# One 2 MB load of gate/up weights an expert in place of two of 1 MB

## The chip, the cores and the metric

The kernel runs on one core of a Trainium2 chip. The metric is the device time of one execution in microseconds (us). Five engines work beside each other, each in the order of its own program: TensorE (PE, with its weight loads shown apart as PEld), VectorE (DVE), ScalarE (ACT), GpSimd (POOL) and SyncE (SP). SP and POOL issue the transfers (DMA); sixteen DMA engines of the core carry them out. Engines wait for each other by semaphores.

## What is computed

One layer of a decoder over 1088 tokens (1024 of a prompt, 64 of samples): a mixing stage (gated linear attention beside a convolution), then a mixture of experts, then a per-layer embedding and the final norm. The change touches the mixture of experts alone: 32 experts in 4 groups, of which each token takes the top 2 of its best group.

```python
def hier_moe(x, w_grp, b_grp, w_er, b_er, w_gate, w_up, w_down):
    grp_logits = xf @ w_grp.astype(jnp.float32) + b_grp.astype(jnp.float32)
    g_sel = jnp.argmax(grp_logits, axis=-1)
    ...
    top_v, top_i = lax.top_k(sel_logits, TOP_K)
    top_w = jax.nn.softmax(top_v, axis=-1) * g_w
    ...
    for gi in range(N_GROUPS):
        hg = jax.nn.silu(jnp.einsum('nd,edf->nef', x, w_gate[gi])) * jnp.einsum('nd,edf->nef', x, w_up[gi])
        y = y + jnp.einsum('nef,efd->nd', hg * combine[:, gi, :, None], w_down[gi])
    return y
```

D_MODEL is 1024 and an expert's inner width is 256, so an expert's gate and up weights are 1024 x 512 float32 (2 MB) and its down weights 256 x 1024 float32 (1 MB).

## The kernel before, in words

The mixture of experts runs as a chain of slots. A slot is one expert with up to 128 tokens; an expert that more tokens chose gets further slots at the end ("extra" slots, five in this run, so 37 in all). Slot t uses buffers of number s, which is t modulo 2.

What each engine does for a slot, in its program's order:

- PE, `expert(t, s)`: `gate_up(t)` multiplies the slot's tokens with gate and up weights (24 matmuls, L2224, each float32 weight as two float16 parts), `turn_xg(t + 1)` transposes the next slot's tokens (8, L2211), `down(t - 1)` multiplies the slot before with its down weights (8 matmuls, L2242), `turn_h(t)` (2, L2231).
- ACT: `silu(t)` (L1149), `xgT_out(t + 1)` (L1145), then `split_gu(t + 2, s, q)` for q = 0 and 1 (L1141: the float16 high part of a quarter of the gate/up weights), `y_half(t - 1)` (L1155), and `split_gu` for q = 2 and 3.
- DVE: `glu(t)` (L1715), `xgT_out(t + 1)` (L1691), `split_gu(t + 2, s, q)` for q = 0 and 1 (L1687: the low part), `hT_out(t)` (L1719), `y_half(t - 1)` (L1725), `split_gu` for q = 2 and 3. Each low part raises `ws_lo`.
- POOL: `scatter(t)` (L809) writes a slot's results to DRAM, row by row at listed places, as soon as both `y_half` are done; `gather` (L805) behind it fetches the tokens of a later slot. In steady state the gather that follows a slot's `turn_xg` fetches the tokens that PE turns two slots later, into the buffer that this `turn_xg` has freed.
- SP: `expert_io` issues `load_gu(t + 4)` (L628) and then `load_dn(t + 2)` (L634). `load_gu` sends two transfers of 1 MB, each half of the eight 128-row chunks: the first waits until the two first quarters of the buffer's former weights have been split (`ws_lo`), the second until all four have. `load_dn` waits for the matmuls of `down` that read the buffer before (`y_ps`).

SP's transfers and POOL's go through two queues, the page's q1 (hardware_dynamic) and q0 (software_dynamic). In DRAM a partition's gate/up weights of one expert are 16 KB in one run, so half of them are a run of 8 KB; down weights are a run of 8 KB a partition, a token's row is 4 KB.

Of the kernel before, what the change touches and what calls it, by code (L numbers as in the profile page):

```python
# [16 lines left out]
KC = D // P  # L17
# [34 lines left out]
QS = 4  # L52
# [79 lines left out]
def landed(t, s):  # L132

    return 8 * (t - s) + 16
# [7 lines left out]
def late(n, k):  # L142

    return not isinstance(n, int) or n >= k
# [13 lines left out]
def bass_decoder_step(nc, a, o):  # L158

    with ExitStack() as ctx:  # L160
# [3 lines left out]
        def at(start, *shape):  # L164

            n = int(np.prod(shape))
            v = arena[:, start:start + n]
            if len(shape) == 2:
                v = v.rearrange("p (a b) -> p a b", b=shape[1])
            elif len(shape) == 3:  # L170
                v = v.rearrange("p (a b c) -> p a b c", b=shape[1], c=shape[2])
            return v
# [10 lines left out]
        def sem(name):  # L183
            return ctx.enter_context(nc.semaphore(name))
# [30 lines left out]
        h = at(R2, NT, D)  # L215
# [37 lines left out]
        wgu = [at(w, KC, 2 * FF) for w in (R3, R4)]  # L253
# [180 lines left out]
        idw_rdy = sem("idw_rdy")  # L434
        passed = sem("passed")
        xg_in = [sem(f"xg_in{s}") for s in range(2)]
        gu_in = [[sem(f"gu_in{s}{h}") for h in range(2)] for s in range(2)]
        dn_in = [sem(f"dn_in{s}") for s in range(2)]
        ws_hi = sem("ws_hi")
        ws_lo = sem("ws_lo")  # L440
# [63 lines left out]
        def _(sp):  # L504
# [116 lines left out]


            def load_gu(t, s, e):
                for q in range(2):
                    if late(t, 2):
                        sp.wait_ge(ws_lo, QS * (t - 2) + QS // 2 * (q + 1))
                    half = slice(KC // 2 * q, KC // 2 * (q + 1))
                    sp.dma_start(wgu[s][:, half], a["w_gu"][bass.ds(e, 1), :, half].rearrange("a p k f -> (a p) k f")  # L628
                                 ).then_inc(gu_in[s][q], 16)

            def load_dn(t, s, e):
                if late(t, 2):
# [2 lines left out]

            sp.wait_ge(og_rdy, NT)
            load_gu(0, 0, 0)
            load_dn(0, 0, 0)
            xn2_store(NT - 1, 0)
            sp.wait_ge(lg_ps, NT)  # L640
            load_gu(1, 1, 1)
            sp.wait_ge(catT_c, 2 * NT)
            load_dn(1, 1, 1)
# [6 lines left out]
            for n in range(NT - 3):  # L650
                sp.dma_start(pT[n], a["pT"][n]).then_inc(pT_in, 16)
            load_gu(2, 0, 2)
            load_gu(3, 1, 3)

# [209 lines left out]
        def _(act):  # L864
# [270 lines left out]
            warm(ACT.Silu, 2)  # L1135

            def split_gu(t, s, q):
                if q % (QS // 2) == 0:
                    act.wait_ge(gu_in[s][q // (QS // 2)], landed(t, s))
                part = slice(QK * q, QK * (q + 1))  # L1140
                act.activation(wsp[s][0][:, part], wgu[s][:, part], ACT.Copy).then_inc(ws_hi, 1)  # L1141

# [14 lines left out]
            def expert(t, s):  # L1157
                silu(t, s)
                xgT_out(t + 1, 1 - s)
                split_gu(t + 2, s, 0)  # L1160
                split_gu(t + 2, s, 1)
                if late(t, 1):
                    y_half(t - 1, 1 - s)
                split_gu(t + 2, s, 2)
                split_gu(t + 2, s, 3)
# [1223 lines left out]
```

## Time and profile before

| | us |
|---|---|
| median of three runs | 1014.2 |
| the three runs | 1009.64, 1014.2, 1014.34 |
| the profiled execution | 1009.94 |
| its span | 1008.1 |
| of it, the slots of the mixture of experts | from 491 to 870 |

The profile is of one execution. The busy table counts the work of each engine, the tenths in 40 slices (25.2 us each) show when, and the chain that ended last follows the time back from the last instruction. In a timeline row the first number is the start in us from the span's start and the second the duration; where rows are merged, the duration runs from the first start to the last end. "SPq" is a transfer's issue on SP. The rows of "to landing" give the time from a transfer's issue to its last byte.

### The profile page before, as it was taken

The page shows a single profiled execution, that of the slowest core. Times are in us where ns is not written, and L with a number is a line of the kernel's source. Part 1 is how long each engine was busy: PE and PEld are TensorE (multiplying, and loading weights), DVE is VectorE, ACT ScalarE, POOL GpSimd, SP SyncE. Part 2 cuts the span into 40 slices and gives each one's busy share as a digit, 9 for nine tenths or more (in the row PEclk, how much of TensorE's full clock was granted, in tenths as well). Part 3 has the DMA queues.
Part 4 walks back from the last instruction along what each step waited for, and adds up shares of the span by engine and source line. Part 5 has one row for each costly group of instructions (what it writes and reads, how often), then busy time and mean ns, then how long its engine had stood idle before and what let it go on. Part 6 is the DMA issues. An engine that isn't in the chain of part 4 may idle for free.

```text
span 1008.1 us, 13887 instructions
## 1 busy us (share of the span) xinstructions
PE 919.8 (91%) x4855; PEld 495.8 (49%) x4855; DVE 705.1 (70%) x846; ACT 489.7 (49%) x774; POOL 203.4 (20%) x197
## 2 busy tenths in 40 slices
PE   3999889999997889993299999999999999999995
PEld 2666545555554445552144555544444445445442
DVE  6689987898856644436867677676767667457774
ACT  5533043343437533324056556565556546446775
POOL 3000184990000211110111222212121223100000
PEclk9999989999999899996599999999999999999998
DMA  8346191001005222218579999999999987722421
GB/s 287 110 140 176 25 62 43 1 1 43 1 1 170 95 84 84 83 58 334 191 268 392 391 379 339 344 380 363 372 357 356 356 295 288 274 85 70 159 105 63
DMA packets 57444, 192.17 MB, mean 191 GB/s; under 512 B 19820, under 2 KB 25656, under 8 KB 42680
## 3 DMA queue, kind: packets, MB, share of 16 engines
q1 hardware_dynamic: 46104, 172.62, 49.2%
q0 software_dynamic: 11296, 18.98, 5.2%
q8 instruction: 27, 0.44, 0.2%
q14 instruction: 17, 0.14, 0.0%
HBM read 182.47 MB, written 31.10 MB: 212 GB/s over the span
## 4 chain that ended last, share of the span: by engine, by line
PE 67%; DVE 16%; DMA 8%; issue 5%; ACT 3%; POOL 1%; SPq 0%; DVEq 0%; POOLq 0%; ACTq 0%
PE psum L2224 14%; PE psum L2242 9%; PE psum L1909 9%; PE psum L2300 8%; PE psum L2114 8%; DVE arena L1333 7%; DMA arena<-xn,ids 6%; PE psum L2211 4%; PE psum L2290 3%; PE psum L2176 2%; DVE arena L1359 1%; PE psum L1869 1%; PE psum L1940 1%; DMA arena<-in_x 1%; PE psum L2167 1%
## 5 line engine op out<-in xcount | busy, mean ns | idle before, releaser
L2224 PE MATMUL psum<-arena 128*128 128x512 f16 x888 | 201.0, 383 | 4.4 <-DVE arena L1691 4.4
L1687 DVE TENSOR_TENSOR arena<-arena 128x1024 f16<-128x1024 f32 x148 | 174.3, 1218 | 2.6 <-ACT arena L1141 2.6
L1333 DVE SCALAR_TENSOR_TENSOR arena<-arena,wc 128x1024 f32<-128x1024 f32 x120 | 164.9, 1374 | 3.3
L1141 ACT ACTIVATE arena<-arena 128x1024 f16<-128x1024 f32 x148 | 147.2, 1048 | 0.0
L2224 PEld LDWEIGHTS psum<-arena 128*128 128x128 f16 x888 | 87.5, 99 | 104.0 <-DVE arena L1691 5.0
L2242 PE MATMUL psum<-arena 128*128 128x512 f32 x296 | 133.2, 593 | 1.2 <-DVE arena L1725 1.2
L1909 PE MATMUL psum<-arena 128*128 128x512 f16 x504 | 115.2, 386 | 0.0
L1869 PE MATMUL psum<-arena 128*128 128x384 f16 (+1 forms) x576 | 91.3, 321 | 0.8 <-DVE arena L1299 0.8
L2114 PE MATMUL psum<-arena 128*128 128x512 f16 x384 | 88.8, 389 | 3.1 <-DVE arena L1511 1.6
L2300 PE MATMUL psum<-arena 128*128 128x512 f16 x384 | 84.3, 379 | 0.0
L809 POOL DMA_INDIRECT yrows<-arena,idy x31 | 35.1, 1131 | 238.7 <-DVE arena L1725 231.1
L2242 PEld LDWEIGHTS psum<-arena 128*128 128x128 f32 x296 | 53.4, 190 | 54.6 <-issue 54.5
L1909 PEld LDWEIGHTS psum<-arena 128*128 128x128 f16 x504 | 48.8, 99 | 60.1 <-issue 7.1
L1691 DVE TENSOR_TENSOR arena<-psum,arena 128x1024 f16<-128x1024 f32 x37 | 45.3, 1224 | 40.5 <-ACT arena L1145 40.5
L1869 PEld LDWEIGHTS psum<-arena 128*128 128x128 f16 x576 | 56.8, 99 | 33.8 <-issue 2.9
L1149 ACT ACTIVATE arena<-psum 128x256 f32<-128x256 f32 x37 | 14.2, 384 | 120.7 <-PE psum L2224 120.7
L2114 PEld LDWEIGHTS psum<-arena 128*128 128x128 f16 x384 | 38.4, 102 | 47.6 <-issue 5.9
L1715 DVE TENSOR_TENSOR arena<-arena,psum 128x256 f32<-128x256 f32 x37 | 15.6, 421 | 63.1 <-ACT arena L1149 63.1
L2300 PEld LDWEIGHTS psum<-arena 128*128 128x128 f16 x384 | 37.6, 98 | 43.9 <-issue 0.6
L2211 PE MATMUL psum<-cst,arena 128*128 128x128 f32 x368 | 49.2, 278 | 9.2 <-DMA arena<-xn,ids 9.2
L1145 ACT ACTIVATE arena<-psum 128x1024 f16<-128x1024 f32 x37 | 37.8, 1022 | 37.3 <-PE psum L2211 37.3
L2211 PEld LDWEIGHTS psum<-cst,arena 128*128 128x128 f32 x368 | 42.9, 143 | 21.4 <-DMA arena<-xn,ids 14.6
(300 smaller groups left out, 1167.6 us busy)
## 6 DMA issues: line engine op xcount, KB each, us to landing
arena<-in_w_gu SPq DMA_DIRECT2D x74, 1024.0 KB, 8.8
arena<-in_w_dn SPq DMA_DIRECT2D x37, 1024.0 KB, 7.0
arena<-yrows SPq DMA_DIRECT2D x18, 512.0 KB, 4.7
side<-in_w_tok SPq DMA_DIRECT2D x16, 388.0 KB, 3.6
arena<-in_x SPq DMA_DIRECT2D x9, 512.0 KB, 4.7
xn<-arena SPq DMA_DIRECT2D x9, 512.0 KB, 2.9
out_y<-arena SPq DMA_DIRECT2D x9, 512.0 KB, 3.0
arena<-in_w_cv SPq DMA_DIRECT2D x4, 1024.0 KB, 7.4
```

The source lines that it names most:

```text
L1141: act.activation(wsp[s][0][:, part], wgu[s][:, part], ACT.Copy).then_inc(ws_hi, 1)
L1145: act.activation(xgT[s][0], psum[:, 0:2, :].rearrange("p a (b c) -> p (a b) c", c=P), ACT.Copy).then_inc(xgT_a, 1)
L1333: dve.scalar_tensor_tensor(acc, src, w[:, k:k + 1], acc, ALU.mult, ALU.add).then_inc(conv, 1)
L1687: dve.tensor_tensor(wsp[s][1][:, part], wgu[s][:, part], wsp[s][0][:, part], ALU.subtract).then_inc(ws_lo, 1)
L1691: dve.tensor_tensor(xgT[s][1], psum[:, 0:2, :].rearrange("p a (b c) -> p (a b) c", c=P), xgT[s][0], ALU.subtract).then_inc(xgT_v, 1)
L1869: x = pe.matmul(psum[:, 2 * b + part, 0:WIDE[b]], wcv[c % 2][w][:, k, col:col + P], xnT[m][:, k, b * BLK:b * BLK + WIDE[b]], start=k + w + ...
L1909: x = pe.matmul(out, xnT[w][:, k, bass.ds(n * P, P)], wtok[m][:, k, col:col + width], start=k + w + m == 0, stop=k == KC - 1 and w == 1)
L2114: x = pe.matmul(psum[:, 2 * j + half, :], catT[j][w][:, k, :], wout[m][:, k, half * 512:(half + 1) * 512], start=k + w + m == 0, stop=k == ...
L2211: x = pe.transpose(psum[:, k // 4, (k % 4) * P:(k % 4 + 1) * P], src[:, k * P:(k + 1) * P], ident)
L2224: x = pe.matmul(psum[:, 2 + s, :], xgT[s][w][:, k, :], wsp[s][m][:, k, :], start=k + w + m == 0, stop=k == KC - 1 and w == 1)
L2242: x = pe.matmul(psum[:, 6 + half, :], hT[:, k, :], wdn[s][:, k, half * 512:(half + 1) * 512], start=k == 0, stop=k == FC - 1)
L2300: x = pe.matmul(psum[:, 2 + 4 * j + half, :], x3T[j][w][:, k, :], wgate[k][m][:, 0, half * 512:(half + 1) * 512], start=k + w + m == 0, st ...
```

## The change

The two transfers of `load_gu` become one of 2 MB with one semaphore a buffer. It waits for all four quarters of the buffer's former weights, as the second half did; on ACT the first quarter of `split_gu` waits for the whole transfer, and the third no longer waits for a transfer of its own.

```diff
@@ -434,7 +434,7 @@
-        gu_in = [[sem(f"gu_in{s}{h}") for h in range(2)] for s in range(2)]
+        gu_in = [sem(f"gu_in{s}") for s in range(2)]
@@ -621,12 +621,9 @@
             def load_gu(t, s, e):
-                for q in range(2):
-                    if late(t, 2):
-                        sp.wait_ge(ws_lo, QS * (t - 2) + QS // 2 * (q + 1))
-                    half = slice(KC // 2 * q, KC // 2 * (q + 1))
-                    sp.dma_start(wgu[s][:, half], a["w_gu"][bass.ds(e, 1), :, half].rearrange("a p k f -> (a p) k f")
-                                 ).then_inc(gu_in[s][q], 16)
+                if late(t, 2):
+                    sp.wait_ge(ws_lo, QS * (t - 1))
+                sp.dma_start(wgu[s], a["w_gu"][bass.ds(e, 1)].rearrange("a p k f -> (a p) k f")).then_inc(gu_in[s], 16)
@@ -1135,8 +1132,8 @@
             def split_gu(t, s, q):
-                if q % (QS // 2) == 0:
-                    act.wait_ge(gu_in[s][q // (QS // 2)], landed(t, s))
+                if q == 0:
+                    act.wait_ge(gu_in[s], landed(t, s))
                 part = slice(QK * q, QK * (q + 1))
                 act.activation(wsp[s][0][:, part], wgu[s][:, part], ACT.Copy).then_inc(ws_hi, 1)
```

On SP, in the loop over slots (one slot of the two in the loop's body), before (`in_w_gu` and `in_w_dn` are the gate/up and the down weights in DRAM, `arena` the buffer in SBUF; sizes are partitions x float32 numbers):

```order
L628 ISA [waits ws_lo]
L628 DMA arena<-in_w_gu 128x2048
L626 REGISTER_ALU
L628 ISA [waits ws_lo]
L628 DMA arena<-in_w_gu 128x2048
L633 REGISTER_ALU
L634 ISA [waits y_ps]
L634 DMA arena<-in_w_dn 128x2048
```

and with the change, whose lines from L626 on stand three lower:

```order
L626 ISA [waits ws_lo]
L626 DMA arena<-in_w_gu 128x4096
L630 REGISTER_ALU
L631 ISA [waits y_ps]
L631 DMA arena<-in_w_dn 128x2048
```

One transfer of 4096 numbers a partition stands where two of 2048 stood, at the place of the second.

On ACT, one slot of the loop, before (`gu_in00` and `gu_in01` are the two halves of buffer 0):

```order
L1149 ACTIVATE arena<-psum 128x256 [waits gu_ps]
L1144 REGISTER_ALU
L1145 ACTIVATE arena<-psum 128x1024 [waits xgT_ps]
L1139 ISA
L1141 ACTIVATE arena<-arena 128x1024 [waits gu_in00]
L1141 ACTIVATE arena<-arena 128x1024
...
L1155 ACTIVATE arena<-psum 128x512 [waits y_out1]
L1141 ACTIVATE arena<-arena 128x1024 [waits gu_in01]
L1141 ACTIVATE arena<-arena 128x1024
```

and with the change:

```order
L1146 ACTIVATE arena<-psum 128x256 [waits gu_ps]
L1141 REGISTER_ALU
L1142 ACTIVATE arena<-psum 128x1024 [waits xgT_ps]
L1136 ISA
L1138 ACTIVATE arena<-arena 128x1024 [waits gu_in0]
L1138 ACTIVATE arena<-arena 128x1024
...
L1152 ACTIVATE arena<-psum 128x512 [waits y_out1]
L1138 ACTIVATE arena<-arena 128x1024 x2
```

No work changes its place on ACT; the wait ahead of the third quarter is gone, and the one ahead of the first is for the whole transfer.

## Rows read from the trace of the kernel before

**Rows 1.** The page: DMA share and rate in 40 slices of 25.2 us.

```profile
DMA  8346191001005222218579999999999987722421
GB/s 287 110 140 176 25 62 43 1 1 43 1 1 170 95 84 84 83 58 334 191 268 392 391 379 339 344 380 363 372 357 356 356 295 288 274 85 70 159 105 63
```

**Rows 2.** The chain that ended last, 525 to 870 us: start, duration, what.

```profile
599.65 5.18 PE psum L2224 x24
...
701.83 11.11 DMA arena<-xn,ids
```

**Rows 3.** Busy time, clock, DMA share and rate of three stretches.

```profile
core 0: us, PE busy (x) PEld busy (x) DVE busy (x) ACT busy (x) POOL busy (x), PEclk, DMA share, GB/s
525.00:603.00 78.00, 78.00 (x339) 39.56 (x338) 57.09 (x65) 46.28 (x56) 17.22 (x17) 1.00 1.00 382
603.00:642.00 39.00, 39.00 (x171) 19.82 (x170) 28.62 (x33) 23.14 (x28) 9.49 (x9) 1.00 0.93 342
...
671.00:805.00 134.00, 131.49 (x566) 65.48 (x564) 93.63 (x106) 76.24 (x93) 29.16 (x28) 1.00 0.97 362
```

**Rows 4.** Timeline around one slot, 599.4 to 614.5 us: SP, POOL, PE, ACT, DVE.

```profile
599.60 0.34 SPq L634 DMA_DIRECT2D arena<-in_w_dn  x1
600.76 3.53 SPq L628 DMA_DIRECT2D arena<-in_w_gu  x2
...
612.12 1.11 POOL L809 DMA_INDIRECT yrows<-arena,idy  x1 [7.27 <-DVE arena L1725]
613.54 1.01 POOL L805 DMA_INDIRECT arena<-xn,ids  x1 [0.31 <-issue]
...
604.67 1.04 PE L2211 MATMUL psum<-cst,arena 128*128 128x128 f32 x8
...
606.66 2.00 ACT L1141 ACTIVATE arena<-arena 128x1024 f16<-128x1024 f32 x2
...
611.14 2.35 DVE L1687 TENSOR_TENSOR arena<-arena 128x1024 f16<-128x1024 f32 x2
```

**Rows 5.** Gathers (L805): first one; 525–600 (8); 603–640 (4); 642–670 (3).

```profile
DMA to landing us min/median/max: 4.8/4.8/4.8
DMA to landing us min/median/max: 8.3/8.9/10.6
DMA to landing us min/median/max: 7.0/7.4/7.7
DMA to landing us min/median/max: 9.4/9.8/10.3
```

**Rows 6.** Gathers 671–803 (14), and who waited; the five from 823 on.

```profile
  PEld psum L2211: 7.2, 10
  PE psum L2211: 2.4, 5
...
DMA to landing us min/median/max: 9.9/11.1/11.7
DMA to landing us min/median/max: 3.2/6.4/6.9
```

**Rows 7.** Gate/up transfers (L628), issue to landing: 603–640 (8), 671–803 (27).

```profile
DMA to landing us min/median/max: 6.9/7.4/8.7
DMA to landing us min/median/max: 9.4/12.8/14.1
```

**Rows 8.** The page: packets by size, packets by queue, issues of weights.

```profile
DMA packets 57444, 192.17 MB, mean 191 GB/s; under 512 B 19820, under 2 KB 25656, under 8 KB 42680
...
q1 hardware_dynamic: 46104, 172.62, 49.2%
q0 software_dynamic: 11296, 18.98, 5.2%
...
arena<-in_w_gu SPq DMA_DIRECT2D x74, 1024.0 KB, 8.8
arena<-in_w_dn SPq DMA_DIRECT2D x37, 1024.0 KB, 7.0
```

## The prediction, made before the changed kernel ran

> **What bounds the kernel now.** I read the 40 slices first, to find where transfers matter at all. From slice 21 on, for 14 slices, the DMA engines are busy nine tenths of the time or more, at 274 to 392 GB/s [rows 1]. That is the chain of expert slots, and the change touches nothing else. Then I read the chain that ended last inside this stretch [rows 2]. Up to about 671 us it consists of PE's own matmuls; after that its longest pieces are gathers of 11 us. So two limits stand close together, and the table by stretch says how close [rows 3]: from 525 to 642 PE never idles (78.00 of 78.00 us, 39.00 of 39.00), and from 671 to 805 it idles 2.5 us of 134, at full clock throughout, while the DMA engines are 93 to 100% busy.
>
> Next the timeline of a slot [rows 4]. A slot takes 9.71 us (SP issues the next load of down weights 9.71 us after the one at 599.60). PE's transpose `turn_xg` starts at 604.67, and the gather for the slot after next is issued at 613.54, 8.87 us later. It stands so late because POOL first issues the scatter (612.12), which waits for DVE's copy of the results. The transpose that needs this gather comes two slots after 604.67. If a gather takes L us from issue to landing, two slots therefore take at least 8.9 + L, and a slot takes the larger of 9.71 and (8.9 + L)/2. The bound changes hands at L = 10.5.
>
> The landings fit this. In the stretches up to 670 the medians are 8.9, 7.4 and 9.8 us [rows 5], under the 10.5. From 671 on the median is 11.1 and PE waits for gathers, 7.2 us as seen on its weight loads and 2.4 on its matmuls [rows 6]. The formula gives (8.9 + 11.1)/2 = 10.0 us a slot there. **The margin is thus 0.7 to 3.1 us of gather time in one half of the chain, and nothing in the other.** Whatever makes gathers slower is paid there.
>
> **What the change moves.** It takes one issue a slot from SP. SP has three issues of 0.34 us in 9.71 us [rows 4], so one less is worth nothing. The whole transfer leaves where the second half left, 3.2 us after the first (3.53 less an issue of 0.34, [rows 4]). Three costs follow.
>
> *The later landing.* In the quiet stretch a half lands 7.4 us after its issue [rows 7], and ACT needs the first half for the next but one slot. A transfer issued at 603.95 that lands with today's second half, 7.4 us later, is there at 611.4; ACT's split with it starts two slots after 606.66 less the slot already passed, at 616.4 [rows 4]. That leaves 5.0 us, and it costs nothing. In the loaded stretch landings take 12.8 us, up to 14.1 [rows 7]. Then the whole is there at 616.8 to 618.1, against a split that starts a little later than 616.4 because slots are longer (two of 10.0 in place of 9.71: 617.0). So the split is late by 0 to 1 us there. DVE's copy stands behind the splits and the scatter and gather behind the copy, so this can lengthen two slots by up to 1 us: at most 0.5 x 14 = 7 us, and I take 0, the median's value.
>
> *Transfers left without work.* The DMA engines would lose time if the queue ran empty in the 3.2 us. The load of down weights that goes ahead at 599.60 hides it: with its median of 7.0 us [rows 8] it lands at 606.6, 2.7 us after the whole gate/up load is issued. So 0; if that cover were gone, the queue would stand empty for up to 3.2 us a slot.
>
> *The size of a packet.* This is the term that decides. 74 + 37 weight transfers and four others of 1 MB, of 128 rows each, are 14,720 rows of 8 KB; the page has 57,444 - 42,680 = 14,764 packets of 8 KB or more [rows 8]. So a row of 8 KB travels as one packet. With the change a row of gate/up weights is 16 KB in one run, and I expect one packet of twice the length. The gathers go through the other queue: 11,296 packets for 76 gathers and scatters (37 slots' scatters, 39 gathers), about 149 each, or nine on each of 16 DMA engines [rows 8]. The first gather, ahead of the loop's loads, lands in 4.8 us; beside weights they take 7.4 to 11.1 [rows 5, 6]. An 8 KB packet takes one DMA engine 8192 B / (382 GB/s / 16) = 0.34 us [rows 3]. Nine of them are 3.1 us and eighteen (the scatter ahead has nine packets too) 6.2, so gathers should take 7.9 to 11.0 if every packet of POOL's lets one of SP's go first. That is nearly what they take.
>
> The Trainium skill, "DMA: Bandwidth & Descriptors", section "Queues, rings and completion order", says that each DMA engine takes turns between its queues and changes only at the end of a packet. By that rule the term below is right, and without it the term is 0; the spread of 4.8 to 11.1 us agrees with the rule.
>
> The price of the longer packet: a load has eight packets of 16 KB on each DMA engine (128 rows by 16), each holding the other queue up 0.34 us longer. If each holds up one packet of POOL's, L grows by 8 x 0.34 = 2.8 us. The ends: 0, if gathers only meet down weights or an empty queue, and 6.2 if all eighteen packets of scatter and gather meet a long one, which takes more long packets than one load has. I take 2.8, since the whole load is now issued at the very time of the gather.
>
> **The sum.** With L + 2.8:
> - 525–600, 8 gathers at 8.9: (8.9 + 11.7)/2 = 10.3, 0.6 more a slot: 4.8 us.
> - 603–640, 4 at 7.4: (8.9 + 10.2)/2 = 9.55, under 9.71: 0.
> - 642–670, 3 at 9.8: 10.75, 1.0 more: 3.1 us.
> - 671–803, 14 at 11.1: on top, 11.4 against 10.0, 1.4 x 14 = 19.6. But part of the 11.1 is a queue that has filled up (loads that land in 12.8 us, not 7.4), and it drains when slots get longer. Starting from 9.8, the stretch before, gives 10.75, 0.7 x 14 = 9.8. I take the middle, 14.7.
> - The five extra slots: gathers land in 6.4 us [rows 6] and 2.8 more is about at the bound: 1 us, 0 to 3.
>
> Together 23.6 us. On the profiled execution (1009.94, of which 1.8 lies outside the span) this is 1033.5. The three runs before stand at 1009.64, 1014.2 and 1014.34; a run after may be like the one or the other, so I add the sum to their middle, 1012: **1036 us**. If L grows by half as much (1.4) the same steps give about 8 us, with 4.5 about 45: 1020 to 1057 for this case.
>
> **Rivals.**
> 1. *Nothing happens.* The 16 KB row is cut into packets no longer than today's, or the queue's turns don't hang on the packet's size. Then only the later issue remains, worth 0 to 7 us: 1012 to 1019, most likely 1014. For it: nothing in the profile shows a packet of over 8 KB on SP's queue. Against it: rows of 8 KB are not cut.
> 2. *Faster.* From 671 on the transfers are behind (landings grow to 14.1 us), so fewer and longer packets could move the same bytes in less time. If handling packets and transfers costs the DMA engines enough that this stretch falls back to PE's 9.71 us a slot, it gains (10.0 - 9.71) x 14 = 4 us and nothing elsewhere, as PE is never idle there: 1006 on the profiled execution, 1008 on the runs' middle, 1004 to 1009. The point from which it decides is a gather of 10.5 us: under it, PE sets the pace. Against it: the DMA engines' 0.97 at 362 GB/s leaves little to gain [rows 3], and gathers would have to get shorter while the packets ahead of them get longer. The Trainium skill, "DMA: Bandwidth & Descriptors", section "Anatomy of one DMA — SWDGE (gpsimd) path", puts a transfer at about 2.0 us plus its bytes over 436 GB/s; by that an estimate for two of 1 MB in series is 8.8 us and for one of 2 MB 6.8. No row here shows that fixed part, since transfers overlap.
> 3. *The load becomes late.* The loop of load and split takes over: issue, landing, ACT's split at its start to DVE's fourth low part, 613.5 - 606.7 = 6.8 us later [rows 4], next issue. Two slots take at least landing + 7; at 14.1 this is 10.55 a slot against 10.0, 0.55 x 14 = 8 us: 1020. It needs the worst landing in every slot, and drains as slots get longer. I count it with the forecast's low end.
>
> **How the numbers follow.** Longer packets that hold up the gathers, with rival 3 beside them: 0.66, at 1036, of which under a tenth lies above 1056. No effect: 0.23. Faster: 0.11. A change within 0.5% of 1014.2, or 5 us, is about what a measurement of this kernel cannot tell from none, and rival 1 lies there. The range takes in rival 1 from 1010 and leaves out rival 2 and the top of the forecast's own: 1010 to 1056. The forecast's own range is 1020 to 1057.
>
> **What would show it.** Right: gather medians of 10 to 13 us in all stretches but 603–640, PE waiting for gathers before 671 as well, and some 4,700 packets fewer on SP's queue (37 x 128) with as many bytes. If the packets are fewer and the gathers are not longer, the turns are not by packet. If the packets are as many, rival 1 holds. If gate/up landings end ACT's waits, rival 3. If DMA share falls while PE waits, the cover of the second term is gone.

## The result, and the profile after

The changed kernel takes 1026.3 us in the median of four runs (1020.55 to 1030.83) against 1012.5 of the kernel before in four (1009.64 to 1014.34). The ratio is 1.0136, with a 95% interval from 1.0077 to 1.0195: slower by 13.8 us, where 24 were forecast; 1026.3 lies in the forecast's own range of 1020 to 1057. The profiled execution took 1020.55 us, its span is 1018.7.

The page of the changed kernel, in the order of the rows shown of before [rows 1, 8] (lines from L626 on stand three lower):

```profile
DMA  8345271010013332146689998999999988721421
GB/s 289 106 154 158 42 44 43 1 42 1 1 45 125 113 103 66 69 186 247 236 320 382 337 349 311 348 346 342 349 336 356 343 292 318 262 92 62 159 110 62
DMA packets 52116, 192.17 MB, mean 189 GB/s; under 512 B 19228, under 2 KB 25064, under 8 KB 42088
...
q1 hardware_dynamic: 40776, 172.61, 48.7%
q0 software_dynamic: 11296, 18.98, 5.3%
...
arena<-in_w_gu SPq DMA_DIRECT2D x37, 2048.0 KB, 10.2
arena<-in_w_dn SPq DMA_DIRECT2D x37, 1024.0 KB, 7.5
```

SP's queue carries the same bytes in 46,104 - 40,776 = 5,328 packets less. The packets of 8 KB or more were 14,764 and are 52,116 - 42,088 = 10,028: 4,736 less, or 37 loads x 128 rows. The rest are small: those under 512 B fell from 19,820 to 19,228, by 592, or 37 x 16, and those go with the number of transfers. So a row of 16 KB does travel as one packet.

The chain that ended last, in the same stretch as [rows 2] and a little beyond it (start, duration, what; three of its longest pieces):

```profile
530.25 12.07 DMA arena<-xn,ids
551.30 13.18 DMA arena<-xn,ids
...
653.95 13.27 DMA arena<-xn,ids
```

Before, the first gather among the 25 longest pieces of the chain stood at 681.50 us; now gathers stand among them from the first slots on, and for up to 14 us each. Busy time by stretch (the columns of [rows 3]), and who waited for a gather from 525 to 820 us (us in total, times, longest):

```profile
525.00:603.00 78.00, 73.92 (x317) 36.44 (x317) 54.66 (x62) 43.36 (x53) 15.91 (x15) 1.00 0.95 361
603.00:642.00 39.00, 37.19 (x161) 18.85 (x160) 26.59 (x32) 22.70 (x28) 8.29 (x8) 1.00 0.89 329
...
671.00:805.00 134.00, 125.25 (x541) 62.41 (x540) 90.87 (x103) 72.63 (x89) 27.70 (x26) 1.00 0.93 344
```

```profile
PEld psum L2208 <- DMA arena<-xn,ids: 24.9, 16, 2.6
PE psum L2208 <- DMA arena<-xn,ids: 17.0, 15, 2.1
```

The same rows of the kernel before:

```profile
PEld psum L2211 <- DMA arena<-xn,ids: 7.8, 12, 1.2
PE psum L2211 <- DMA arena<-xn,ids: 2.4, 5, 0.7
```

PE's matmuls stand still for gathers 17.0 us where it was 2.4, a difference of 14.6. That is near the size of the whole loss. PE's clock is 1.00 in both. The gathers' landings, after, in the stretches 525–600 (7), 603–640 (4), 642–670 (3) and 671–815 (14), to be read beside [rows 5, 6]:

```profile
DMA to landing us min/median/max: 8.7/12.1/13.3
DMA to landing us min/median/max: 8.0/8.6/10.3
DMA to landing us min/median/max: 9.8/11.9/13.3
DMA to landing us min/median/max: 10.1/11.5/14.4
```

To size the stretches, the starts of PE's `turn_xg` for slots 3, 18 and 32, before and then after:

```profile
526.85 1.04 PE L2211 MATMUL psum<-cst,arena 128*128 128x128 f32 x8
672.62 1.04 PE L2211 MATMUL psum<-cst,arena 128*128 128x128 f32 x8
812.97 1.04 PE L2211 MATMUL psum<-cst,arena 128*128 128x128 f32 x8
```

```profile
521.38 1.04 PE L2208 MATMUL psum<-cst,arena 128*128 128x128 f32 x8
677.03 1.04 PE L2208 MATMUL psum<-cst,arena 128*128 128x128 f32 x8
823.50 1.09 PE L2208 MATMUL psum<-cst,arena 128*128 128x128 f32 x8
```

Slots 3 to 18 took 145.8 us and take 155.7 (+9.9); slots 18 to 32 took 140.4 and take 146.5 (+6.1). Together this is 16.0 us. The two profiled executions differ by 10.6 us only, mostly because the first slot's `turn_xg` starts at 490.52 us after and at 495.55 before. That start lies between 490.5 and 497.1 us in all the profiles of this document. Nothing here ties it to an edit, so what an edit does is read from the slots behind it.

### The profile page after: what moved, and what is told of

Same layout as the page of the kernel before. It is cut to its first block, busy times and chain, and to the rows that moved or that the text cites. A ratio compares the mean times of both kernels' runs of the same rounds, so it can differ in the third digit from the quotient of the medians.

```text
span 1018.7 us, 13753 instructions
## 1 busy us (share of the span) xinstructions
PE 917.3 (90%) x4855; PEld 494.7 (49%) x4855; DVE 705.3 (69%) x846; ACT 490.0 (48%) x774; POOL 206.0 (20%) x197
## 2 busy tenths in 40 slices
DMA packets 52116, 192.17 MB, mean 189 GB/s; under 512 B 19228, under 2 KB 25064, under 8 KB 42088
## 3 DMA queue, kind: packets, MB, share of 16 engines
q1 hardware_dynamic: 40776, 172.61, 48.7%
## 4 chain that ended last, share of the span: by engine, by line
PE 59%; DVE 16%; DMA 14%; issue 6%; ACT 3%; POOL 1%; DVEq 0%; SPq 0%; POOLq 0%; ACTq 0%
DMA arena<-xn,ids 12%; PE psum L2221 10%; PE psum L1906 9%; PE psum L2297 8%; PE psum L2111 8%; DVE arena L1330 6%; PE psum L2239 6%; PE psum L2208 4%; PE psum L2287 3%; PE psum L2173 2%; DVE arena L1684 1%; DVE arena L1356 1%; PE psum L1937 1%; ACT arena L1142 1%; PE psum L1866 1%
## 6 DMA issues: line engine op xcount, KB each, us to landing
arena<-in_w_gu SPq DMA_DIRECT2D x37, 2048.0 KB, 10.2
```

## The experiments

Three things change together: a packet is twice as long, the first half leaves 3.2 us later, and one transfer with one semaphore stands for two (so that ACT's first split waits for the whole). The theory was that the packet does it; the rivals were the later issue and the single transfer. Ratios are to the kernel before on the same chip, with their 95% intervals.

### One transfer, issued late, in packets of 8 KB

The weights lie in DRAM as two halves of an expert, so that a partition's load is two runs of 8 KB.

```diff
-        w_gu=cat([w_exp_gate[0], w_exp_up[0]], -1).reshape(NE, KC, P, 2 * FF).transpose(0, 2, 1, 3),
+        w_gu=cat([w_exp_gate[0], w_exp_up[0]], -1).reshape(NE, 2, KC // 2, P, 2 * FF).transpose(0, 3, 1, 2, 4)
+        .reshape(NE, P, 2, -1).transpose(0, 2, 1, 3),
...
-                sp.dma_start(wgu[s], a["w_gu"][bass.ds(e, 1)].rearrange("a p k f -> (a p) k f")).then_inc(gu_in[s], 16)
+                sp.dma_start(wgu[s].rearrange("p (q k) f -> p q (k f)", q=2), a["w_gu"][bass.ds(e, 1)].rearrange("a q p f -> (a p) q f")).then_inc(gu_in[s], 16)
```

> The changed kernel, still one transfer of 2 MB with one semaphore, issued late, but the weights lie in DRAM as two halves (128 runs of 8 KB each), so that a packet is 8 KB as before. Packet theory (a 16 KB packet holds a gather's packets up longer): the loss of 13.8 us goes nearly all, 1012 to 1017 us, gathers from 525 to 600 us back to a median of about 9 us from 12.1, and PE waits for gathers as long as in the kernel before (10 us) give or take 5. Late-issue theory (the load now falls on the gather's time, whatever its packets): stays at 1022 to 1030, gathers stay near 12. One-transfer theory (a single 2 MB transfer or its one semaphore costs the time): 1022 to 1030.

Measured: 1011.8 us, ratio 1.0001 (0.9972 to 1.0029). Its queue on the page, and PE's waits for gathers from 525 to 820 us:

```profile
q1 hardware_dynamic: 45512, 172.61, 49.1%
```

```profile
PEld psum L2208 <- DMA arena<-xn,ids: 9.5, 11, 1.6
PE psum L2208 <- DMA arena<-xn,ids: 4.6, 7, 1.1
```

The queue has 46,104 - 45,512 = 592 packets less than before: the 16 small ones of each load that is saved, and no others. One transfer and the late issue are still there, and the loss is gone with the long packets. Its gathers from 525 to 600 and from 671 to 815 us:

```profile
DMA to landing us min/median/max: 9.2/10.3/11.4
DMA to landing us min/median/max: 6.8/10.9/11.8
```

From 525 to 600 they land in 10.3 us, not the 9 that I expected: 1.4 us over the kernel before comes with the late single transfer, and the rest of the way to 12.1 is the packet's. Both rivals fall as main causes.

### Two transfers, both issued late, in packets of 8 KB

```diff
-                        sp.wait_ge(ws_lo, QS * (t - 2) + QS // 2 * (q + 1))
+                        sp.wait_ge(ws_lo, QS * (t - 1))
```

> The kernel before, two transfers of 1 MB with 8 KB packets, but the first half also waits for all four quarters, so that both go when the second did. Packet theory: 1012 to 1017, gathers as before to 1 us more. Late-issue theory: 1022 to 1030, gathers at 11 to 12 from 525 to 600. One-transfer theory: as before, 1010 to 1015.

Measured: 1006.0 us, ratio 0.9915 (0.9877 to 0.9954): faster, which no theory had expected. So I measured it a second time, over more executions.

> e2_two_late once more with more rounds, to see whether the late issue alone gains: 1003 to 1007 (0.9915 again) if it does, within 3 us of the kernel before if e2 was drawn luckily. In both cases by way of the gathers: with the late issue the loads ahead of them land in 9.5 us, not 12.8, in the last stretch.

Measured: 1007.4 us, ratio 0.9961 (0.994 to 0.9982). So the late issue of two transfers alone is a gain of 4 us, smaller than the first time. In this second profile the gate/up loads and then the gathers land, from 671 to 815 us:

```profile
DMA to landing us min/median/max: 7.9/9.5/11.3
DMA to landing us min/median/max: 6.3/10.5/11.4
```

The loads took 12.8 us before [rows 7], the gathers 11.1 [rows 6]. 10.5 is just the bound below which PE does not wait, and PE's matmuls wait 1.1 us for gathers from 525 to 820, not 2.4. A likely reason is that a load that is issued later has fewer bytes waiting ahead of the gathers; no run shows this by itself. By the starts of `turn_xg` (524.89, 671.78 and 809.39 us for slots 3, 18 and 32) the slots up to 18 take 1.1 us more than before, and those from 18 to 32 take 2.7 less. This is 1.6 of the 4 us; the rest is not in these slots.

### Two transfers of 1 MB in packets of 16 KB

To keep the long packets with two transfers, the load was cut by partitions. Both go at the late time, and ACT's first split waits for both (those lines of the edit are left out here).

```diff
...
                 for q in range(2):
+                    half = slice(P // 2 * q, P // 2 * (q + 1))
+                    sp.dma_start(wgu[s][half], a["w_gu"][bass.ds(e, 1), half].rearrange("a p k f -> (a p) k f")
                                 ).then_inc(gu_in[s][q], 16)
...
```

> Two transfers of 1 MB again, one for partitions 0 to 63 and one for 64 to 127, each partition's 16 KB in one run, so packets of 16 KB; both wait for all four quarters and ACT's first split waits for both. Packet theory: as slow as the changed kernel, 1022 to 1030, gathers at about 12 from 525 to 600. One-transfer theory: back to 1010 to 1015. Late-issue theory: 1022 to 1030 too, so this run tells only the one-transfer theory apart.

Measured: 1276.2 us in the median of four runs from 1249.9 to 1285.9, and this says nothing on either theory. The stretches show the DMA engines at a share of 1.01 and 0.95 but at 0.61 and 0.53 of the rate of before [rows 3]. PE is idle for 39 and 31% of the time, and its mean granted clock is 0.85 and 0.78:

```profile
525.00:603.00 78.00, 47.24 (x181) 24.05 (x179) 33.87 (x39) 25.96 (x33) 11.66 (x10) 0.85 1.01 233
671.00:805.00 134.00, 92.28 (x318) 47.42 (x319) 55.31 (x61) 44.59 (x54) 18.78 (x14) 0.78 0.95 193
```

To see whether the 64 neighbouring partitions of a transfer are the difference, the next run takes the even partitions and then the odd ones:

```diff
-                    half = slice(P // 2 * q, P // 2 * (q + 1))
+                    half = slice(q, P, 2)
```

> As e3_two_16k (two transfers of 1 MB, packets of 16 KB, both late), but one for the even and one for the odd partitions, so that each spreads over all 128 partitions' range. e3 took 1276 us at a DMA share near 1 and 193 to 233 GB/s, which says nothing on packets; if that came from having one half of the partitions at a time, it is gone here. Packet theory: 1020 to 1030, gathers near 12 us from 525 to 600. One-transfer theory: 1003 to 1010.

Measured: 1024.8 us, ratio 1.0129 (1.0077 to 1.0182), the changed kernel's time with two transfers. PE's waits from 525 to 820 us:

```profile
PEld psum L2212 <- DMA arena<-xn,ids: 22.0, 19, 2.3
PE psum L2212 <- DMA arena<-xn,ids: 13.1, 14, 1.8
```

So the 64 neighbouring partitions were the difference in the run before. And the number of transfers matters little beside the packet: two late ones of 8 KB packets come to 0.9961, two late ones of 16 KB packets to 1.0129.

### Packets of 4 KB

Two transfers at the old times, with the weights in DRAM in four parts (`w_gu` reshaped with 4 in place of 2, as above):

```diff
-                    sp.dma_start(wgu[s][:, half], a["w_gu"][bass.ds(e, 1), :, half].rearrange("a p k f -> (a p) k f")
+                    sp.dma_start(wgu[s][:, half].rearrange("p (c k) f -> p c (k f)", c=2),
+                                 a["w_gu"][bass.ds(e, 1), 2 * q:2 * (q + 1)].rearrange("a c p f -> (a p) c f")
```

> The kernel before with the weights in DRAM in four parts an expert (128 runs of 4 KB each): two transfers of 1 MB at the old times, packets of 4 KB. Packet theory: gathers get shorter by up to 16 x 0.17 = 2.7 us, about 1.4 (medians near 7.5, 6.5 and 8.5 us in the three stretches up to 670), the last stretch falls back toward 9.71 us a slot, 0.29 x 14 = 4 us less: 1006 to 1010. Late-issue and one-transfer theory: as before, 1010 to 1015.

Measured: 1007.5 us, ratio 0.9936 (0.9909 to 0.9964). And as one late transfer, the third point beside 8 and 16 KB:

```diff
-                sp.dma_start(wgu[s], a["w_gu"][bass.ds(e, 1)].rearrange("a p k f -> (a p) k f")).then_inc(gu_in[s], 16)
+                sp.dma_start(wgu[s].rearrange("p (q k) f -> p q (k f)", q=4), a["w_gu"][bass.ds(e, 1)].rearrange("a q p f -> (a p) q f")).then_inc(gu_in[s], 16)
```

> The changed kernel's one late transfer with the weights in DRAM in four parts an expert (runs of 4 KB), so packets of 4 KB: the third point beside e1_one_8k (8 KB, ratio 1.000) and the changed kernel (16 KB, 1.014), all with the same issue. Packet theory: gathers shorter than in e1 by 1 to 2 us (medians near 9, 8, 9 and 10 in the four stretches), PE waits for them less than 5 us beyond the first slot: 1003 to 1008, ratio 0.993 to 0.997. If 8 KB is short enough already, as e1: 1009 to 1014. If many short packets slow the weights down, the load lands over 12.5 us after its issue and ACT waits for it: above 1012.

Measured: 1006.3 us, ratio 0.9934 (0.9911 to 0.9958). Its gathers from 525 to 600 us, and the waits for transfers from 525 to 820:

```profile
DMA to landing us min/median/max: 7.8/8.3/9.3
```

```profile
ACT arena L1138 <- DMA arena<-in_w_gu: 12.7, 9, 2.2
PEld psum L2208 <- DMA arena<-xn,ids: 3.4, 6, 0.8
PE psum L2208 <- DMA arena<-xn,ids: 0.7, 3, 0.3
```

With the same single, late transfer:

| packet | gathers 525–600, median us | PE's matmuls waiting for gathers, 525–820, us | ratio |
|---|---|---|---|
| 4 KB | 8.3 | 0.7 | 0.9934 |
| 8 KB | 10.3 | 4.6 | 1.0001 |
| 16 KB | 12.1 | 17.0 | 1.0136 |

All three columns rise with the packet's length, at the same issue. They do not rise in proportion to it: the gathers gain 2.0 us from 4 to 8 KB and 1.8 from 8 to 16. At 4 KB ACT begins to wait for the load itself, 12.7 us in all, and the kernel is still the fastest of the three.

### One or two transfers, at the same packets and place in DRAM

> Two transfers of 1 MB, both issued late, as in e2_two_late, but with the weights in DRAM as in e1_one_8k (two halves of 128 runs of 8 KB). It differs from e1 only in that two transfers stand for one. If one transfer instead of two costs something of its own, this is as fast as e2: 1002 to 1008. If e1 lost the 6 us to the other layout in DRAM, it is as e1: 1009 to 1015.

The edit joins the late wait of the two transfers with the halved `w_gu`. Measured: 1007.8 us, ratio 0.9974 (0.9944 to 1.0004), between the one late transfer in this layout (1.0001) and the two in the old one (0.9961), and not clearly off either. Whether one late transfer in place of two costs something by itself, up to 0.4%, stays open.

### Taking the gathers off the path

The gather goes ahead of the scatter on POOL.

```diff
             def expert_io(t, s):
                 pl.wait_ge(xgT_ps, t + 2)
                 gather(t + 3, 1 - s, ids[:, t + 3:t + 4])
-                if t == 0:
-                    pl.wait_ge(idy_rdy, 1)
-                pl.wait_ge(y_a, t + 1)
-                pl.wait_ge(y_v, t + 1)
-                scatter(t, s, idy[:, t:t + 1])
+                if t:
+                    results(t - 1, 1 - s)
...
+            results(NE - 2, (NE - 2) % 2)
```

(`results` holds the removed lines.) First in the kernel before, then in the changed one:

> The kernel before with the gather issued ahead of the scatter on POOL: it then leaves some 1 us after the transpose that frees its buffer, not 9 us after it, so a gather may take 18 us before PE waits. Packet theory (the gathers' wait is what bounds the last stretch before, and the whole loss after): PE waits for gathers only in the first slots, the last stretch falls from 10.0 to between 9.71 and 9.85 us a slot: 1006 to 1010.

> The changed kernel with the same reordering on POOL. Packet theory: the gathers are still slow (12 us or more) but nobody waits for them, so the loss goes and the time is within 4 us of the kernel before with that reordering, 1004 to 1012. If the change cost its time in another way (the DMA engines run empty while the load is held back, or the load lands too late for the splits), it stays 8 us or more above that kernel.

Measured: 1006.7 us, ratio 0.9953 (0.9926 to 0.998), and 1005.0 us, ratio 0.9931 (0.9906 to 0.9956). In the reordered changed kernel the gathers are still slow; from 525 to 600 and from 671 to 815 us they land in

```profile
DMA to landing us min/median/max: 6.4/10.0/10.4
DMA to landing us min/median/max: 10.9/12.8/13.6
```

In the last stretch 12.8 us is more than the 11.5 without the reordering; from 525 to 600 it is 10.0, less than the 12.1 without it and than the 12 that I expected. PE no longer waits for one of them between 525 and 820 us, in either kernel. Busy time of the reordered changed kernel by stretch, with full PE time in each:

```profile
525.00:603.00 78.00, 78.00 (x339) 39.68 (x338) 57.23 (x65) 46.63 (x58) 17.16 (x17) 1.00 0.97 383
671.00:805.00 134.00, 134.00 (x585) 68.41 (x584) 94.66 (x108) 75.99 (x93) 28.62 (x27) 1.00 0.97 372
```

So the change cost what it cost through the gathers: held-back loads and the whole load's later landing are in this kernel too, and it is faster than the kernel before. Both kernels with the early gather beat both kernels without it.

> Both edits that came out faster than the kernel before: both halves issued late (e2_two_late, 0.9915) and the gather ahead of the scatter on POOL (e5_before_early, 0.9953). In e5 PE is never idle from slot 3 to 32 any more, so by the packet theory nothing is left for the late issue to win: 1003 to 1008, the slots at 9.71 us as in e5. If the late issue gains somewhere else than at the gathers, the two add up: 996 to 1001.

Measured: 1005.1 us, ratio 0.9938 (0.9915 to 0.9962). The late issue of two transfers adds nothing that shows (0.9938 against 0.9953) once no gather is waited for.

## Why the prediction was right or wrong

**The bound.** Right as a mechanism, and too low as a sum. The rule that a slot takes (8.9 + L)/2 once L is over 10.5 gives, with the median of 12.1, 10.5 us from 525 to 600; PE's `turn_xg` of slot 12 starts at

```profile
615.96 1.04 PE L2208 MATMUL psum<-cst,arena 128*128 128x128 f32 x8
```

so nine slots from 521.38 take 10.51 us each. From slot 18 to 32 the rule gives (8.9 + 11.5)/2 = 10.2, or 142.8 us, and 146.5 were measured. The landings there spread from 10.1 to 14.4 us. A gather that is late lengthens its slot in full, and one that is early gives nothing back, since no slot goes under 9.71. A median does not hold this, so the fit in the first stretch is in part luck.

**The packet.** Right in mechanism, and shown by the one transfer with 8 KB packets, by the two with 16 KB, and by the three packet lengths. That the DMA engines take turns by packet stays argued: no row here shows the turns, and a rise out of proportion to the length (2.0 us, then 1.8) is not what the price of 0.34 us a packet says. In the first three stretches of the forecast, up to slot 18, 7.9 us were expected and 9.9 measured. Part of this is luck. The growth of L, taken as 2.8 for the packet alone, was 3.2 at the median from 525 to 600; 1.8 of it lies between 8 and 16 KB at equal issue, and the other 1.4 came with the late single transfer, which the sum had put at nothing. In the quiet stretch the gathers stayed under the bound, as expected, though PE lost 1.8 us there.

**The last stretch.** This is the term that was mis-sized: 14.7 us expected, with ends of 9.8 and 19.6, and 6.1 measured, under the lower end. (The lower end itself is 10.5, as 10.75 against 10.0 is 0.75 a slot.) The sum reckoned with gathers of 12.6 to 13.9 us there, and they landed in 11.5. How much of it is the packet's, the one late transfer with 8 KB packets tells; its `turn_xg` for slots 3, 18 and 32:

```profile
524.29 1.04 PE L2208 MATMUL psum<-cst,arena 128*128 128x128 f32 x8
671.93 1.09 PE L2208 MATMUL psum<-cst,arena 128*128 128x128 f32 x8
812.41 1.04 PE L2208 MATMUL psum<-cst,arena 128*128 128x128 f32 x8
```

It takes 147.6 and 140.5 us where the kernel before takes 145.8 and 140.4. So at equal issue the packet costs 8.0 us up to slot 18 and 6.0 from there on, and the late single issue 1.8 and 0.1. From 671 us on the packet lengthens gathers by 0.6 us at the median (10.9 to 11.5), not by 2.8. The queue of loads did drain, as the lower end assumed. The down weights show it; from 671 us on they land, before, with the one late transfer of 8 KB packets, and after, in

```profile
DMA to landing us min/median/max: 7.2/10.8/11.7
DMA to landing us min/median/max: 7.6/8.7/10.0
DMA to landing us min/median/max: 6.4/7.8/8.8
```

Two of these 3 us come with the late single transfer, and one with the long packets and the longer slots they make. Why the packet then costs a gather only 0.6 us is open.

**The later landing.** I took 0, with up to 7 us of cost, and for the one transfer this holds within the noise: 1.0001 at 8 KB, though its slots took 1.9 us more. That the late issue of two transfers gains 0.4% was not foreseen.

**Transfers without work.** The DMA share did fall, from 0.93 to 1.00 down to 0.89 to 0.95, which I had named as a sign that the cover is gone. It is no such sign: with the early gather the same loads, issued at the same place, reach 0.97 in the first and the last stretch. The share fell while slots with as many bytes took longer.

**The extra slots.** 1 us expected, none seen: four slots from slot 32 take 38.8 us before and 38.9 after.

**The rivals.** Nothing happens: fell, the row is one packet and the gathers do depend on its length. Faster: fell; the packet cost time, and one transfer for two gained none even at 8 KB (1.0001), so a fixed part of a transfer does not show. What gained were other edits: shorter packets, two transfers issued later, the early gather. The load becomes late: fell, ACT waits for no load from 525 to 820 us, after.

## What to carry to other kernels

Where gathers on GpSimd's queue that PE soon waits for share the DMA engines with bulk loads, as in this kernel, the length of a contiguous run in a bulk load is a setting of its own: it moves how long a gather takes, while one transfer or two at the same packets made a far smaller difference, if any (1.0001 against 0.9961 and 0.9974 at 8 KB). Shorter runs (4 KB here) shorten the gathers at some cost to the loads; but the cheaper remedy is to issue the gather as soon as its buffer is free, ahead of work on the same queue that waits for something else. And a load issued as early as its buffer allows is not free when gathers share the DMA engines: issuing two transfers later, where they still land in time, took 0.9% off this kernel in one measurement and 0.4% in a second; with one transfer no such gain showed.

## What the runs showed of the hardware that I had not expected

Loads of 64 neighbouring partitions at a time run the DMA engines at a share of 0.95 to 1.01 and 193 to 233 GB/s, and gate/up loads of 1 MB land after 18 to 21 us in place of 7 to 13, by the medians of the stretches; even and odd partitions in turn run at 337 to 362 GB/s and do not have this cost. The Trainium skill, "DMA: Bandwidth & Descriptors", section "The descriptor swizzle", says that partitions 0 to 63 lie on one half of the SBUF's ports and 64 to 127 on the other. The two runs agree with this: one keeps to a half of the ports at a time, the other has both. That the ports are the cause, no run here shows.
